# Unrolled expert passes with nine weight slots, token block 0 normalised first, and dense products between local attention units

### What is the reference?

```python
def layer_norm(x, g, b):
    xf = x.astype(jnp.float32)
    mu = jnp.mean(xf, axis=-1, keepdims=True)
    var = jnp.mean(jnp.square(xf - mu), axis=-1, keepdims=True)
    return ((xf - mu) * lax.rsqrt(var + LN_EPS) * g + b)

def swa_sink_attention(x, w_in, b_in, sinks, rel_bias, w_out):   # 16 query heads, 2 key heads
    proj = x @ w_in + b_in
    ...
    s = jnp.einsum('bnqkgd,bnskd->bnkgqs', q, kb) * (SWA_HEAD_DIM ** -0.5)
    ...
    p = jax.nn.softmax(jnp.concatenate([s, sink], axis=-1), axis=-1)[..., :-1]
    o = jnp.einsum('bnkgqs,bnskd->bnqkgd', p, vb).reshape(bsz, t, SWA_QDIM)
    return o @ w_out

def moe_swiglu(x, w_router, w_gate, w_up, w_down):   # 8 experts, 1024 -> 3584 -> 1024
    ...
    for e in range(N_EXPERTS):
        h = jax.nn.silu(xf @ w_gate[e]) * (xf @ w_up[e])
        out = out + gates[:, e:e + 1] * (h @ w_down[e])

for i in range(DEPTH):      # mixer i, then a dense or an expert feed-forward
    x = layer_norm(ALPHA_2 * x + h, ln_g[i, 0], ln_b[i, 0])
    ...
    x = layer_norm(ALPHA_2 * x + f, ln_g[i, 1], ln_b[i, 1])
```

### What was edited?

The experts are written out in place of a loop, and their weights go round nine slots: two more, one in a constant's place and one in the rows' buffer. The slot results are scaled by their gate, split into high and low, and returned by two passes with the 0/1 matrix `selectT`, in place of one float32 product with `weighT`; a product with one column makes the gates of the slots. At each of the seven norms that a projection follows, ScalarE normalises token block 0 while VectorE is at block 1; block 0 is turned over, scaled and shifted by ScalarE and block 1 by VectorE, and some projections (`by_token`) take all of block 0 before they wait for block 1. In the local attention stage the keys and values are projected first, then half of the queries; the other half and half of the output projection (contraction 0 to 511) are laid between the attention units as the generator `woven`, and the rest of the output projection follows.

```diff
 
...
 W_WIDTH = {"bf": 32, "ba": 128, "router": 64}
 W_SLOTS, R_SLOTS, BANKS = 4, 4, 8
-E_SLOTS, E_HIGHS = 7, 6
-LOADED, RAISED, LOWERED = 7, 5, 3
+E_SLOTS, E_OVER, E_HIGHS = 9, 7, 6
+RAISED, LOWERED = 5, 3
...
+    def slot(self, e, j):
+
+        return (e * E_LOADS + j) % E_SLOTS if isinstance(e, int) else j % E_OVER
+
+    def uses(self, slot):
+        return (NE * E_LOADS + E_SLOTS - 1 - slot) // E_SLOTS
+
...
+            def chunk(name, w, src, kt, width, after=None, by_token=False):
...
-                            for g in range(each // 4):
-                                pe.wait_ge(*group_split.nth(at, after + (half * each // 4 + g) * NT + t + 1))
                         for k in range(each):
                             kk = half * each + k
+                            if after is not None and k % 4 == 0:
+                                group = t * 2 + kk // 4 if by_token else kk // 4 * NT + t
+                                pe.wait_ge(*group_split.nth(at, after + group + 1))
                             if t == 0 and k == each // 2:
                                 pe.wait_ge(*low_ready.nth(at, quarter + 1))
...
+            def norm_transposes(name, n, by=None):
+
+                hand_back()
+                turned_before = 4 if (by or at).part in LAYERS else 0
+                for t in range(NT):
+                    for q in range(2):
+                        if t == 0:
+                            pe.wait_ge(*first_ready.nth(by or at, 2 * n + q + 1))
+                        else:
+                            pe.wait_ge(*h_ready.nth(by or at, turned_before + 2 * n + q + 1))
+                        pe.wait_ge(*psum.vacant(at, (name, t, q)))
+                        bank = banks[psum.slot(at, (name, t, q))]
+                        for i in range(4):
+                            f = (4 * q + i) * P
+                            last = turn_over(bank[:, i * P:(i + 1) * P], x[:, t, f:f + P], ident)
+                        last.then_inc(*psum.fills(at, (name, t, q)))
+
...
-                                    pe.wait_ge(*group_split.nth(at, after + 2 * NT))
+                                    pe.wait_ge(*group_split.nth(at, after + 4))
                             last = product(bank[:, g * S:(g + 1) * S], [v[:, k, g, :] for v in parts_],
...
-            for c in range(2):
-                run(chunk(("wq", c), ("wq", c), hTs, KD, 512, None if c else 12))
-            run(chunk(("wkv", 0), ("wkv", 0), hTs, KD, 256))
+            norm_transposes("wxT", 1)
+            run(chunk(("wkv", 0), ("wkv", 0), hTs, KD, 256, 12, True))
+            run(chunk(("wq", 0), ("wq", 0), hTs, KD, 512))
             hand_back()
             pe.wait_ge(*zB_ready.nth(at, 1))
-            transposes("wqT", wq, 8, None, 0)
             transposes("wkT", wkd, 2, None, 0)
-            pe.wait_ge(*qkT_ready.nth(at, 6))
...
+            def late_queries():
+
+                parts_ = [[v.rearrange("p (k n) -> p k n", k=4) for v in split_weights(("wq", 1, half))]
+                          for half in range(2)]
+                for c in range(2):
+                    for t in range(NT):
+                        job = ("wq1", c, t)
+                        pe.wait_ge(*psum.vacant(at, job))
+                        bank = banks[psum.slot(at, job)]
+                        for kk in range(KD):
+                            half, k = divmod(kk, 4)
+                            if c == 0 and t == 0 and k % 2 == 0:
+                                pe.wait_ge(*low_ready.nth(at, 2 * SPLIT[at.part].index(("wq", 1, half)) + 1 + k // 2))
+                            last = product(bank[:, 0:256], [v[:, kk, t * P:(t + 1) * P] for v in hTs],
+                                           [v[:, k, c * 256:(c + 1) * 256] for v in parts_[half]], kk == 0, kk == KD - 1)
+                        last.then_inc(*psum.fills(at, job))
+                        if c == 1 and t == 1:
+                            used.extend([(("wq", 1, 0), job), (("wq", 1, 1), job)])
+                        yield
+                    pe.wait_ge(*zB_ready.nth(at, 3 + c))
+                    pe.wait_ge(*psum.vacant(at, ("wqT1", c)))
+                    bank = banks[psum.slot(at, ("wqT1", c))]
+                    for i in range(4):
+                        f = (4 + 2 * c + i // 2) * P
+                        last = turn_over(bank[:, i * P:(i + 1) * P], wq[:, i % 2, f:f + P], ident)
+                    last.then_inc(*psum.fills(at, ("wqT1", c)))
...
+            def output(kind, q, n):
+
+                pe.wait_ge(*low_ready.nth(at, 2 * SPLIT[at.part].index((kind, n, 0)) + 2))
+                parts_ = [v.rearrange("p (k n) -> p k n", k=4) for v in split_weights((kind, n, 0))]
+                for t in range(NT):
+                    job = (kind, n, t)
+                    pe.wait_ge(*group_split.nth(at, 16 + NT * q + t + 1))
+                    pe.wait_ge(*psum.vacant(at, job))
+                    bank = banks[psum.slot(at, job)]
+                    for k in range(4):
+                        last = product(bank[:, :], [v[:, 4 * q + k, t * P:(t + 1) * P] for v in woTs],
+                                       [v[:, k, :] for v in parts_], k == 0, k == 3)
+                        if k == 0:
+                            hand_back()
+                    last.then_inc(*psum.fills(at, job))
+                    if t == NT - 1:
+                        used.append(((kind, n, 0), job))
+                    yield
+
+            def woven():
+
+                yield from late_queries()
+                transposes("woT", wo, KD, y_ready, 4, 0, 1, quarters=(0,))
+                yield
+                for n in range(2):
+                    yield from output("woa", 0, n)
+
+            weave = woven()
             u = 0
...
             u = 16
             window_T(u - 1)
             window_out(u - 2)
             window_out(u - 1)
-            transposes("woT", wo, KD, y_ready, 4)
-            for n in range(2):
-                run(chunk(("wout", n), ("wout", n), woTs, KD, 512, None if n else 16))
-            transposes("mxT", x, KD, h_ready, 9, 1, NT)
...
+            assert next(weave, None) is None
+            transposes("woT", wo, KD, y_ready, 4, 0, 1, quarters=(1,))
+            run(output("wob", 1, 0), output("wob", 1, 1))
+            norm_transposes("mxT", 2)
+            run(chunk(("router", 0), ("router", 0), hTs, KD, NE, 20, True))
...
+                        own = select.bitcast(F32)
                         for t in range(NT):
-                            last = turn_over(bank[:, t * P:(t + 1) * P], weigh[:, t, :], ident)
+                            turn_over(bank[:, t * P:(t + 1) * P], own[:, t, :], ident)
+                        for t in range(NT):
+                            last = mm(bank[:, 256:257], own[:, t, :], now[:, 0, t:t + 1], start=t == 0, stop=t == NT - 1)
                         last.then_inc(*psum.fills(at, ("weigh", 0)))
                 acc = []
...
-                        last = mm(bank[:, :], weighT[:, t, :], chosen_out[:, half, :], start=True, stop=True)
+                        mm(bank[:, :], selectT[:, t, :], chosen_out[0][:, half, :], start=True, stop=False)
+                        last = mm(bank[:, :], selectT[:, t, :], chosen_out[1][:, half, :], start=False, stop=True)
...
+            def first_norm():
+
+                state["var"] += 1
+                act.wait_ge(*var_ready.nth(a.at, state["var"]))
+                do(inv[:, 0:1], inv[:, 0:1], ACT.Sqrt).then_inc(*std_ready.event(a.at))
+                state["centre"] += 1
+                act.wait_ge(*centre_ready.nth(a.at, state["centre"]))
+                for n in range(2):
+                    half = x[:, 0, n * 512:(n + 1) * 512]
+                    do(half, half, ACT.Identity, scale=inv[:, 0:1], bias=meanvar[:, 0, 0:1]).then_inc(*first_ready.event(a.at))
+
+            def high_shifted_rows(name, scale, shift, late, between=lambda q: None):
+
+                def raise_group(t, q):
+                    act.wait_ge(*psum.vacated(a.at, (name, t, q)))
+                    f, cols = slice(4 * q, 4 * q + 4), slice(t * P, (t + 1) * P)
+                    do(hT_high[:, f, cols], hT[:, f, cols], ACT.Copy).then_inc(*group_high.event(a.at))
+
+                for q in range(2):
+                    act.wait_ge(*psum.full(a.at, (name, 0, q)))
+                    bank = banks[psum.slot(a.at, (name, 0, q))]
+                    for i in range(4):
+                        n = 4 * q + i
+                        o = do(hT[:, n, 0:P], bank[:, i * P:(i + 1) * P], ACT.Identity,
+                               scale=modc[:, scale + n:scale + n + 1], bias=modc[:, shift + n:shift + n + 1])
+                    o.then_inc(*psum.frees(a.at, (name, 0, q)))
+                    raise_group(0, q)
+                    if q == 0:
+                        late()
+                for q in range(2):
+                    raise_group(1, q)
+                    between(q)
...
+            def second_root():
```

(143 more changed lines are left out.)

252 lines of the change are left out of this document (139 added, 113 removed).

### What does the profiler show before the change?

The page is one execution under the profiler, slowest core; times in us unless marked ns, Lnnn a source line. Parts: engine busy times, 40 slices in busy tenths (PEclk is TensorE's granted clock), DMA queues, the critical chain, the costliest instruction groups (busy, mean ns, idle before and its releaser), DMA issues.

```text
span 2960.6 us, 38168 instructions
## 1 busy us (share of the span) xinstructions
PE 2680.3 (91%) x13972; PEld 2275.5 (77%) x13972; DVE 2178.9 (74%) x2747; ACT 1504.0 (51%) x1773; POOL 24.2 (1%) x46
## 2 busy tenths in 40 slices
PE   7988889998988889978989988699999999999997
PEld 6767669876776679868879967588888888888885
DVE  6766587778765777665676556678989889898886
ACT  2243435433334345444324334367777777777774
POOL 0000000000000000000000000000000000000000
PEclk9999899999899999988999997699999999999998
DMA  9633345576533355442114572278989889898985
GB/s 353 255 139 131 122 168 201 206 279 246 203 132 119 142 194 206 161 150 72 58 70 157 176 234 86 115 290 339 365 340 367 338 343 360 338 365 339 368 336 204
DMA packets 104712, 671.10 MB, mean 227 GB/s; under 512 B 11984, under 2 KB 12240, under 8 KB 27136
## 3 DMA queue, kind: packets, MB, share of 16 engines
q1 hardware_dynamic: 97584, 622.08, 56.2%
q0 software_dynamic: 6992, 47.19, 4.8%
HBM read 665.03 MB, written 4.19 MB: 226 GB/s over the span
## 4 chain that ended last, share of the span: by engine, by line
PE 44%; DVE 21%; PEld 16%; issue 8%; ACT 7%; DMA 3%; PEldq 0%; DVEq 0%; ACTq 0%; SPq 0%
PE bank L809 12%; PE bank L811 11%; PE bank L810 11%; DVE W_low L1986 7%; PEld bank L811 5%; PEld bank L809 5%; PEld bank L810 5%; ACT W_high L1554 3%; PE bank L1201 3%; DMA W<-in_w_expert 1%; DVE work L2071 1%; PE bank L866 1%; PEld bank L1438 1%; PE bank L1025 1%; DMA W<-in_w_layer 1%
## 5 line engine op out<-in xcount | busy, mean ns | idle before, releaser
L1986 DVE TENSOR_TENSOR W_low<-W,W_high 128x1024 fp32r<-128x1024 f32 x426 | 496.6, 1207 | 355.4 <-ACT W_high L1554 352.1
L1554 ACT ACTIVATE W_high<-W 128x1024 fp32r<-128x1024 f32 x426 | 421.8, 1039 | 470.0 <-PE bank L811 232.8
L810 PE MATMUL bank<-W_low,arena_parts 128*128 128x512 f32 x1288 | 506.2, 393 | 0.0
L809 PE MATMUL bank<-W_high,arena_parts 128*128 128x512 f32 x968 | 388.7, 402 | 15.6 <-DVE W_low L1986 11.2
L811 PE MATMUL bank<-W_high,arena_parts 128*128 128x512 f32 x968 | 381.2, 394 | 0.0
L811 PE MATMUL bank<-hT_high,W_low 128*128 128x256 f32 x1184 | 339.9, 287 | 0.0
L809 PE MATMUL bank<-hT_high,W_high 128*128 128x256 f32 x1072 | 312.0, 291 | 16.3 <-DVE W_low L1986 8.2
L809 PE MATMUL bank<-W_high,hT_high 128*128 128x512 f32 (+3 forms) x680 | 280.6, 413 | 33.0 <-DVE W_low L1986 10.3
L810 PE MATMUL bank<-hT_low,W_high 128*128 128x256 f32 x1072 | 306.9, 286 | 0.0
L810 PE MATMUL bank<-W_low,hT_high 128*128 128x512 f32 (+4 forms) x720 | 286.7, 398 | 0.0
L810 PEld LDWEIGHTS bank<-W_low,arena_parts 128*128 128x128 f32 x1288 | 244.2, 190 | 49.4
(11 more groups left out here) (387 smaller groups left out, 4630.3 us busy)
## 6 DMA issues: line engine op xcount, KB each, us to landing
W<-in_w_expert SPq DMA_DIRECT2D x192, 1024.0 KB, 4.8
W<-in_w_layer SPq DMA_DIRECT2D x170, 1024.0 KB, 4.9
arena<-in_w_expert SPq DMA_DIRECT2D x144, 1024.0 KB, 4.8
W<-in_w_middle SPq DMA_DIRECT2D x58, 1024.0 KB, 4.9
arena<-in_w_layer POOLq DMA_DIRECT2D x40, 1024.0 KB, 6.1
R<-in_rows_layer SPq DMA_DIRECT2D x70, 256.0 KB, 5.8
R<-in_rows_middle SPq DMA_DIRECT2D x18, 256.0 KB, 6.3
spread<-arena POOLq DMA_DIRECT2D x1, 3072.0 KB, 37.2
```

The costliest lines, as they stand in the source:

```text
L809: mm(bank, lhs[0], rhs[0], start=start, stop=False)
L810: mm(bank, lhs[0], rhs[1], start=False, stop=False)
L1554: do(high_slot(at, w)[:, cols], raw(at, w)[:, cols], ACT.Copy).then_inc(main_highs.filled[main_highs.slot(at, w)], 1)
L1986: tt(lows(at, w)[:, cols], raw(at, w)[:, cols], high_slot(at, w)[:, cols].bitcast(F32), ALU.subtract).then_inc(*low_ready.event(at))
```

### How long did it take before?

| | us |
|---|---|
| median of 3 runs (lowest, highest) | 2966.48 (2960.34, 2971.6) |
| the profiled execution's own time | 2962.43 |
| its span | 2960.6 |
| TensorE matmul busy | 2680.3 (91%) |
| TensorE weight load busy | 2275.5 (77%) |
| VectorE busy | 2178.9 (74%) |
| ScalarE busy | 1504.0 (51%) |
| HBM read | 665.03 MB, 226 GB/s over the span |

### What happened to the run time?

Change in run time: -0.44%.

| kernel | median us (lowest to highest, runs) | ratio to before, 95% interval |
|---|---|---|
| before, beside it | 2965.78 (2960.34 to 2971.6, 8) | 1 |
| after | 2953.9 (2949.49 to 2958.76, 8) | 0.9956 [0.9945, 0.9967] |

The change saves 12 us by the medians, 13 us (10 to 16) by the ratio. 42 us were forecast, and the time lies above the range of 2902 to 2948 us. The profiled execution took 2955.86 us, its span 2954.0 us: 6.6 us less than the span of before, so this pair of profiles shows only half of the gain, and stretches must be compared one by one. Single executions of one kernel lie up to 11 us apart.

The account below looks back on a forecast made before the run. TensorE was taken to bound the expert stage, about 1942 to 2941 us. Experts, norms and attention summed to 2966 - 13 - 16 - 15 = 2922, stated as 2924 us, range 2902 to 2948 us.

Parts of the forecast that it names:

- the woven attention stage gives 15 us: Local attention: 96 dense matmuls moved between the units raise the granted clock and all fits in 46 us, -15 us.
- its added work: Local attention units at the raised clock: VectorE, 32 us busy, and the work added to it hold the 46 us.
- the norms give 16 us: Norms ahead of projections: token block 0 done earlier saves 2 x 4 + 5 x 1.5 = 16 us.
- the experts give 13 us: Expert stage: the return product in two fp32r passes saves 1.8 us less some 0.2 us, 8 x 1.6 = 13 us.
- two more weight slots and the writing out of the loop shorten nothing by themselves: Expert stage: slots seven and eight and the unrolled loop only keep transfers from becoming the limit; no gain counted.

### Why was the prediction wrong?

**The main cause.** The whole gain is the expert stage: with the expert part alone the kernel takes 2952.3 us, with the full change 2953.9 us, and with the norms and the woven attention but the old experts 2967.6 us, where before has 2966.6 us beside it. The period of an expert fell from 126.0 to 124.1 us, and the stage with what follows it by 15.6 us. Of the forecast's other two terms, 16 us for the norms and 15 us for the attention stage, some 3 and 0 us came; that is 28 of the 30 us between the forecast gain of 42 us (44 by its terms) and the measured 12. Either miss alone would have left the time inside the range of 2902 to 2948 us. The 3 us are read from the stretches at the norms, some us either way: norms and weave together changed the median by 1 us, and the interval of the ratio reaches 3 us to either side.

**Wrong: the woven attention stage gives 15 us.** This is the step whose mechanism failed. The forecast took TensorE's time in the units (42.3 of 46 us at a granted clock of 0.55), halved it for the higher clock, and let 22 us of products moved between the units fit beside it in 46 us. The clock rose to 0.84, so that half was right. But the 16 units took 73.1 us where they had 49.5, 23.6 us more for the 22 us moved in, and from the norm ahead of the attention to the end of the output projection both kernels take 123 us. With the weave alone taken out of the change, the kernel took 2950.3 us, no longer than with it. In the units each engine waits for another. The largest waits there, with the woven products (engine, what it wrote, line, releaser: us in total, times, longest):

```profile
ACT probsT L1655 <- PE bank L1064: 22.7, 8, 4.5
DVE arena L3274 <- PE bank L1045: 17.2, 6, 4.7
ACT small L2048 <- DVE small L3282: 12.1, 12, 1.7
...
PE bank L1064 <- DVE small L3294: 8.3, 5, 5.2
```

Without them, in the kernel before, the same pairs:

```profile
ACT probsT L1539 <- PE bank L1012: 13.9, 8, 2.0
DVE arena L3046 <- PE bank L993: 11.0, 8, 5.7
ACT small L1872 <- DVE small L3054: 7.6, 16, 0.9
...
PE bank L1012 <- DVE small L3066: 3.6, 2, 3.0
```

VectorE waits for scores (line 1045) while TensorE, in its order, works off a block of products of 3 to 5 us; then TensorE waits until mask, maximum and reciprocal (lines 3274 to 3294) are through. In TensorE's order the scores of a unit stand one unit ahead and its output two behind, so they take turns. The products also bring work for VectorE in its own order, which the forecast had named ("its added work") and not priced: it was busy 46.5 us in the units against 32.1. One stretch of after's timeline shows both costs:

```profile
1848.61 2.36 DVE L2167 TENSOR_TENSOR W_low<-W,W_high 128x1024 fp32r<-128x1024 f32 x2
...
1849.51 0.70 PE L1045 MATMUL bank<-arena 64*128 64x256 f32 x4
...
1850.89 0.48 DVE L3274 SCALAR_TENSOR_TENSOR arena<-bank,arena 128x128 f32<-128x128 f32 x2
...
1852.91 0.69 DVE L2215 TENSOR_TENSOR arena_parts<-bank,arena_parts 128x512 fp32r<-128x512 f32 x1
...
1853.75 1.08 PE L1064 MATMUL bank<-consts,arena 128*128 128x128 f32 x4 [3.54 <-DVE arena_parts L2215]
...
1855.50 0.77 PE L844 MATMUL bank<-W_high,arena_parts 128*128 128x512 f32 x1
...
1860.95 0.49 DVE L3274 SCALAR_TENSOR_TENSOR arena<-bank,arena 128x128 f32<-128x128 f32 x2 [3.76 <-PE bank L1045]
```

TensorE's scores of a unit end at 1850.2 us. The split of a weight stands ahead of the mask on VectorE and delays it by 0.7 us; behind the mask come the maximum, the exponential on ScalarE, the reciprocal, and the low part of an attention tile for the woven products (line 2215), which ends last. TensorE has nothing ready in its order and idles 3.5 us. Then twelve products run from 1855.5 to 1860.4 us, the most of them at a granted clock of 0.50 after that idle time, and VectorE idles 3.8 us. With about 17 us of the products taken out the units shrank by 11.8 us (73.1 to 61.3), and with the high and low parts of four weights cut to a sliver by 4.2 us (to 68.9). How the rest divides among evictions, residuals and the clock stays open. The Trainium skill (Perfetto Trace Analysis, Optimization Strategy) says that performance may be improved by interleaving regimes with different limits. This case shows the other outcome: a TensorE that was busy 92% of the time at the lower clock turned out, at the higher one, to be one link of a chain, waiting for the others and making them wait.

**Wrong in size: the norms give 16 us.** They give about 3. The forecast counted 1.5 us for each of two narrow and three up projections, and 4 us for each of two that can take token block 0 first. The stretch from the last dense matmul ahead of a norm to the 96th product after it changed by +0.9 and +1.3 us for the up projections of layers 0 and 1, -1.6 us for that of the middle part, -0.5 us for the input of layer 1, and -5.5 us for the input of the middle part, the only large gain, where 1.5 was forecast. The narrow projection there had waited for the split of both blocks; it now takes block 0 by itself, and its first product came 12.2 us behind the last dense one before and 6.1 us after. Up to the next norm 1.5 us are given back behind the up projection of layer 0 and 1.0 us behind the input of the middle part. The other two norms stand where other parts change the order. With the woven stage in both kernels, the one ahead of the keys gave 2.5 us (26.1 to 23.6), of which nothing is left at the end of the stage (123.3 us against 123.5 before). Ahead of the router the first product came 3.1 us earlier (15.0 to 11.9 us behind the last output product), but the first product of the experts didn't (49.0 and 49.6 us behind it). VectorE, ScalarE and TensorE of after at the first up norm, from the last statistics to the first product:

```profile
445.41 0.69 DVE L2340 BATCH_NORM_STATS2 small<-x 128x6 f32<-128x512 f32 x1
445.66 1.51 ACT L1723 ACTIVATE hT<-bank,modc 128x128 f32<-128x128 f32 x4
...
446.38 0.15 DVE L2347 TENSOR_SCALAR small<-small 128x1 f32<-128x1 f32 x1
447.19 0.63 ACT L1716 ACTIVATE hT_high<-hT 128x512 fp32r<-128x512 f32 x1
447.73 0.19 ACT L1740 ACTIVATE small<-small 128x1 f32<-128x1 f32 x1
...
452.71 0.58 PE L844 MATMUL bank<-hT_high,arena_parts 128*128 128x256 f32 x1 [2.00 <-DVE hT_low L2422]
```

And of the kernel before:

```profile
441.14 0.69 DVE L2159 BATCH_NORM_STATS2 small<-x 128x6 f32<-128x512 f32 x1
...
442.12 0.15 DVE L2166 TENSOR_SCALAR small<-small 128x1 f32<-128x1 f32 x1
...
442.30 0.20 ACT L1634 ACTIVATE small<-small 128x1 f32<-128x1 f32 x1 [2.28 <-DVE small L2166]
...
448.38 0.39 PE L809 MATMUL bank<-hT_high,arena_parts 128*128 128x256 f32 x1 [1.73 <-DVE hT_low L2013]
```

Token block 1's variance is ready at 446.5 us, but its root (447.73) stands behind four shifts and a high part of block 0 on ScalarE: 1.2 us late, where before it followed at once. So the last statistics come 7.3 us ahead of the first product, against 7.2 before. The start of block 0 costs as well: VectorE waits for block 0's root and works it in before it goes on with block 1's residual, and from the last dense matmul ahead of the norm to the first after it the stall grew from 10.7 to 11.5 us. At the input of layer 1, where 4 us were forecast, the first product does come 1.7 us earlier, but a projection 512 columns wide takes its weights in two halves, so only 12 matmuls of block 0 run before block 1 is needed.

**Right in size, wrong in its make-up: the experts give 13 us.** They give 12 to 15. The forecast priced the return product of each expert at 1.8 us less 0.2 us for the gate column, and said that two more weight slots and the writing out of the loop shorten nothing by themselves. With the old return product put back and the rest of the change kept, the period is 125.28 us and not 124.14: the return is worth 1.14 us. The two dense products behind the return, of before and of after:

```profile
2312.98 0.80 PE L809 MATMUL bank<-arena_parts 128*128 128x512 f32 x1
2313.62 0.40 PE L810 MATMUL bank<-arena_parts 128*128 128x512 f32 x1
...
2315.62 0.41 PE L844 MATMUL bank<-arena_parts 128*128 128x512 f32 x1
2315.87 0.39 PE L845 MATMUL bank<-arena_parts 128*128 128x512 f32 x1
```

The old return starts at 2309.89 us and the new one at 2313.72, so up to the second dense product it is 3.73 us against 2.15: 1.58 us saved. The gate column with its turns takes 0.58 us where the turns alone took 0.13, which leaves 1.13 us. The slots weren't idle: with seven of them, written out and with the short return, the period is 125.8 us on average and not 124.1. Before, TensorE waited once in each expert for `scores` of a VectorE that ran late, behind a ScalarE that waited for transfers (150 us in all in some five experts; with nine slots no such wait is left). The timeline of before at that place:

```profile
2394.45 0.40 PE L811 MATMUL bank<-W_high,arena_parts 128*128 128x512 f32 x1
2395.40 0.44 PE L1438 MATMUL bank<-consts,scores 128*128 128x128 f32 x2 [0.56 <-DVE scores L3232]
```

The rows the forecast rested on show two dense matmuls and a return, and not this place. That the slots keep transfers from becoming the limit when TensorE gets quicker was right, but it was put at nothing, and it is worth as much as the return: without them 0.2 us of the 1.9 would be left. The Trainium skill (Runtime: NRT & Kernel Launch, Instruction fetch mechanics) says that a taken branch breaks the sequential prefetch of instructions, which would make the writing out the gain. The period of 125.8 us with seven slots written out speaks against that here.

### What carries over to other kernels?

Before products are moved between the steps of an attention loop, find for each engine how long it works in the loop at the higher clock and who it waits for; an engine busy 90% at the lower clock isn't a free one at the higher, and a product laid in its order delays the next step's scores when the loop runs only one step ahead. Whether a longer lead would hide it wasn't tried here. When one engine takes the early half of a job, look where the late half's short link stands on it: here one square root came 1.2 us late behind the early half; putting it first wasn't tried either. And a transfer ring that looks deep enough should be judged by the waits of the engine that reads it, since the limit may lie two engines ahead of the one that counts.

### What did the runs show of the hardware?

TensorE was busy nearly without a break in the attention units of before, with small matmuls and transposes, and yet had its lower clock:

```profile
1814.00:1857.20 43.20, 42.63 (x190) 35.45 (x188) 27.08 (x108) 21.36 (x82) 0.00 (x0) 0.50 0.00 1
```

Busy 42.6 of 43.2 us, it had a granted clock of 0.50, its lower level of 1.2 GHz; with dense products between the units the mean was 0.84. The Trainium skill (TensorE: Matmul & The Clock Gate, What's actually happening) says that the clock is gated down unless activity releases it; by that, the products laid in should raise it, and the trace agrees.

Stretches of identical code differ from one execution to the next. The layer-1 mixer took 373.0 and 375.9 us in two executions of the kernel before, 380.8 us with new norms and old experts, and 376 to 381 us in those with new experts, at a granted clock of 0.91 to 0.93. The expert stage with nine slots, at 1.00, repeats its period within 0.1 us (124.11 to 124.15). A gain of 5 us in the first half can't be read from one pair of profiles.
